# Own rows: eight weight pieces are loaded during the scan, into places that its first eight slots leave

### Which function is being tuned?

```python
_, _, y_x = rwkv_bidir(feats_x, s_cf, s_cb, True)
o_rw = rwkv_out(y_x, feats_x, ...)
# merge_branches: gates, merge and out weights
gates = sigmoid(p[..., OFF_GATE:] + b_gate)
g_na, g_rw = split(gates, 2, axis=-1)
x = x + mod_x[5] * ((g_na * (o_na @ p_na) + g_rw * (o_rw @ p_rw)) @ w_out)
x = x + 0.5 * mod_x[8] * swiglu(modulated_norm(x, norm_ffn2[l], mod_x, 6), ffn2_wg[l], ffn2_wu[l], ffn2_wd[l])
return rmsnorm(x, norm_final)
```

### What was edited?

Eight pieces (all gate weights) are loaded during the scan, four when the first four slots are through and four when the first eight are, each into the places of four slots in kappa, alpha, beta or the values. These eight places are afterwards the phase's ring of raw pieces (8 in place of 7). Gates, modulation rows, gains, token rows and the FFN's inner rows move into other places of the scan's inputs, and the turned rows into those of the own activations. The rows are now loaded behind the first four pieces that the phase itself loads.

```diff
+HOME, HOMES = 4, 2
...
-                act.copy(k.v_tok[:, c], ps[:, V_BANK + c % 2].rearrange("p (t f) -> p t f", f=P)).then_inc(vt_done, 1)
+                act.copy(k.v_tok[c], ps[:, V_BANK + c % 2].rearrange("p (t f) -> p t f", f=P)).then_inc(vt_done, 1)
...
+            for n in range(HOMES):
+                sp.wait_ge(staged_b, 2 * HOME * (n + 1))
+                for p in PAIRS:
+                    sp.wait_ge(w_ready[p], HOME * (n + 1))
+                    sp.wait_ge(st_ready[p], HOME * (n + 1))
+                for j in range(4 * n, 4 * (n + 1)):
+                    sp.dma_start(k.homes[j], k.first_rows[2][j]).then_inc(k.rows_loaded, 16)
...
+ROWS_GATES, ROWS_COLS, ROWS_FF, ROWS_PK = 2 * D // BANK, D // BANK, FT // 2, KT // 2
+def pieces_of_rows(d_gates, d_merge, d_out_w, d_gu, d_down):
+    chunks = [d_gates[n] for n in range(ROWS_GATES)] + [d_merge[n] for n in range(ROWS_COLS)] + [d_out_w[n] for n in range(ROWS_COLS)]
     gu_at, down_at = {}, {}
+    for i in range(ROWS_FF + 1):
+        if i < ROWS_FF:
             gu_at[i] = len(chunks)
+            chunks.append(d_gu[i])
         if i:
             down_at[i - 1] = len(chunks)
+            chunks.append(d_down[i - 1])
     pieces_of, pieces = [], []
     for chunk in chunks:
+        pieces_of.append(range(len(pieces), len(pieces) + chunk.shape[1] // ROWS_PK))
+        pieces += [chunk[:, a:a + ROWS_PK] for a in range(0, chunk.shape[1], ROWS_PK)]
+    return (gu_at, down_at), pieces_of, pieces
...
+    RAW, RING = len(k.homes), 4
+    (gu_at, down_at), pieces_of, pieces = k.first_rows
...
-        kept = KT * NT // (PK * BANK)
-        more = ph.sb("w_raw", [P, RAW - kept, PK, BANK])
-        raw = [k.first[:, n * PK * BANK:(n + 1) * PK * BANK].rearrange("p (t n) -> p t n", n=BANK) for n in range(kept)]
-        raw += [more[:, n] for n in range(RAW - kept)]
+        raw = k.homes
         wh, wl = ph.sb("w_hi", [P, RING, PK, BANK], F32R), ph.sb("w_lo", [P, RING, PK, BANK], F32R)
         own_hi, own_lo = ph.sb("own_hi", [P, KT, CH + 2], F32R), ph.sb("own_lo", [P, KT, CH + 2], F32R)
-        x = ph.sb("x_tok", [P, D])
-        gate = ph.sb("gates", [P, 2 * D])
-        mods = ph.sb("mod_rows", [P, 4, D])
-        gains = ph.sb("gain_rows", [P, 2, D])
+        x = k.spare[2][:, 0:2]
+        gate = k.spare_first[:, 0:2 * D]
+        mods = [k.spare[0][:, 0:2], k.spare[0][:, 2:4], k.spare_first[:, 2 * D:3 * D].rearrange("p (c n) -> p c n", n=BANK),
+                k.spare[2][:, 2:4]]
+        gains = [k.spare[1][:, 2 * r:2 * r + 2] for r in range(2)]
         m = ph.sb("rows", [P, D])
-        th, tl = ph.sb("turned_hi", [P, KT, P], F32R), ph.sb("turned_lo", [P, KT, P], F32R)
-        a = ph.sb("a_rows", [P, 2, H])
+        m2 = m[:].rearrange("p (c n) -> p c n", n=BANK)
+        th, tl = own_hi[:, :, 0:P], own_lo[:, :, 0:P]
+        a = [k.spare_a[:, 2 * n:2 * n + 2] for n in range(2)]
...
             def load(n):
-                if n >= RAW:
-                    sp.wait_ge(lo_done, n - RAW + 1)
+                sp.wait_ge(lo_done, n - RAW + 1)
                 sp.dma_start(raw[n % RAW], pieces[n]).then_inc(loaded[n % RAW], 16)
 
-            load(0)
             for part, buf in enumerate((own_hi, own_lo)):
                 sp.dma_start(buf[:].bitcast(F32), k.d_own[part]).then_inc(own_loaded, 16)
-            load(1)
-            sp.dma_start(gate[:], k.d_bias_rows).then_inc(bias_loaded, 16)
-            for n in range(2, RAW):
+            sp.dma_start(gate, k.d_bias_rows).then_inc(bias_loaded, 16)
+            for n in range(RAW, RAW + 4):
                 load(n)
-            sp.dma_start(x[:], k.d_x_tok).then_inc(rows_loaded, 16)
-            sp.dma_start(mods[:].rearrange("p m d -> p (m d)"), k.d_mod_rows).then_inc(rows_loaded, 16)
-            sp.dma_start(gains[:].rearrange("p m d -> p (m d)"), k.d_gain_rows).then_inc(rows_loaded, 16)
-            for n in range(RAW, N):
+            sp.dma_start(x, k.d_x_tok.rearrange("p (c n) -> p c n", n=BANK)).then_inc(rows_loaded, 16)
+            for r, row in enumerate(mods):
+                sp.dma_start(row, k.d_mod_rows[:, r * D:(r + 1) * D].rearrange("p (c n) -> p c n", n=BANK)).then_inc(rows_loaded, 16)
+            for r, row in enumerate(gains):
+                sp.dma_start(row, k.d_gain_rows[:, r * D:(r + 1) * D].rearrange("p (c n) -> p c n", n=BANK)).then_inc(rows_loaded, 16)
+            for n in range(RAW + 4, N):
                 load(n)
...
                 if q >= RING:
                     act.wait_ge(used, q - RING + 1)
-                act.wait_ge(loaded[q % RAW], 16 * (q // RAW + 1))
+                if q < RAW:
+                    act.wait_ge(k.rows_loaded, 16 * RAW)
+                else:
+                    act.wait_ge(loaded[q % RAW], 16 * (q // RAW))
                 act.copy(wh[:, q % RING], raw[q % RAW]).then_inc(hi_done, 1)
...
-        first_loaded = [whole.enter_context(nc.semaphore(f"{name}_first_loaded")) for name in ("ffn1", "scan")]
+        first_loaded = [whole.enter_context(nc.semaphore(f"{name}_first_loaded")) for name in ("ffn1", "scan", "rows")]
...
+        k.alpha, k.beta = [sb(whole, x, [P, HP, L]) for x in ("alpha", "beta")]
+        v_first = sb(whole, "v_tok_first", [P, HOMES * HOME, HP, P])
+        k.homes = [(a[:, :, n * BANK:(n + 1) * BANK] if a is not None else
+                    v_first[:, n * HOME:(n + 1) * HOME].rearrange("p c u t -> p c (u t)"))
+                   for n in range(HOMES) for a in (k.kappa, k.alpha, k.beta, None)]
+        k.spare = [a[:, :, HOMES * BANK:(HOMES + 1) * BANK] for a in (k.kappa, k.alpha, k.beta)]
+        k.spare_a = k.alpha[:, :, (HOMES + 1) * BANK:]
+        k.spare_first = k.first[:, HP * L:]
+        k.first_rows = pieces_of_rows(w_gate, w_merge, w_out, w_gu, w_down)
         with ExitStack() as rw:
-            k.alpha, k.beta = [sb(rw, x, [P, HP, L]) for x in ("alpha", "beta")]
-            k.v_tok = sb(rw, "v_tok", [P, SLOTS, HP, P])
+            v_rest = sb(rw, "v_tok_rest", [P, SLOTS - HOMES * HOME, HP, P])
+            k.v_tok = [v_first[:, c] for c in range(HOMES * HOME)] + [v_rest[:, c] for c in range(SLOTS - HOMES * HOME)]
```

More of the change, by code:

```diff
@@ L2024, in w_products @@
                     for h in range(2):
-                        mm = pe.matmul(w_of(u)[:, rows_of(h)], kr[:, u, h], k.v_tok[:, i, u, rows_of(h)], start=False,
+                        mm = pe.matmul(w_of(u)[:, rows_of(h)], kr[:, u, h], k.v_tok[i][:, u, rows_of(h)], start=False,
                                        stop=h == 1)
@@ L2045, in state_products @@
                         pe.matmul(at, bket[:, i % 2, u, 0, a:b], usb[:, i % 2, u, a:b], start=True, stop=False)
-                        mm = pe.matmul(at, bket[:, i % 2, u, 1, a:b], k.v_tok[:, i, u, a:b], start=False, stop=True)
+                        mm = pe.matmul(at, bket[:, i % 2, u, 1, a:b], k.v_tok[i][:, u, a:b], start=False, stop=True)
                 mm.then_inc(st_ready[p], 1)
@@ L2103, in _ @@
                             pe.matmul(at[a:b], usb[:, i % 2, u, a:b], ab[:, u, h], start=False, stop=False)
-                            mm = pe.matmul(at[a:b], k.v_tok[:, i, u, a:b], kr[:, u, h], start=False, stop=True)
+                            mm = pe.matmul(at[a:b], k.v_tok[i][:, u, a:b], kr[:, u, h], start=False, stop=True)
                 mm.then_inc(y_ready, 1)
@@ L2127, in own_rows @@
+def pieces_of_rows(d_gates, d_merge, d_out_w, d_gu, d_down):
+    chunks = [d_gates[n] for n in range(ROWS_GATES)] + [d_merge[n] for n in range(ROWS_COLS)] + [d_out_w[n] for n in range(ROWS_COLS)]
     gu_at, down_at = {}, {}
-    for i in range(FF + 1):
-        if i < FF:
+    for i in range(ROWS_FF + 1):
+        if i < ROWS_FF:
             gu_at[i] = len(chunks)
-            chunks.append(d_ffn[0][i])
+            chunks.append(d_gu[i])
         if i:
             down_at[i - 1] = len(chunks)
-            chunks.append(d_ffn[1][i - 1])
+            chunks.append(d_down[i - 1])
@@ L2135, in own_rows @@
     pieces_of, pieces = [], []
     for chunk in chunks:
-        pieces_of.append(range(len(pieces), len(pieces) + chunk.shape[1] // PK))
-        pieces += [chunk[:, a:a + PK] for a in range(0, chunk.shape[1], PK)]
-    N = len(pieces)
+        pieces_of.append(range(len(pieces), len(pieces) + chunk.shape[1] // ROWS_PK))
+        pieces += [chunk[:, a:a + ROWS_PK] for a in range(0, chunk.shape[1], ROWS_PK)]
+    return (gu_at, down_at), pieces_of, pieces
+def own_rows(nc, k, d_out, stored):
+    FF, H, PK = ROWS_FF, BANK // 2, ROWS_PK
+    GATES, COLS2, M0, O0 = ROWS_GATES, ROWS_COLS, ROWS_GATES, ROWS_GATES + ROWS_COLS
+    RAW, RING = len(k.homes), 4
+    (gu_at, down_at), pieces_of, pieces = k.first_rows
+    N, CHUNKS = len(pieces), len(pieces_of)
@@ L2172, in mod @@
         def mod(name):
-            return mods[:, rows_of[name]]
+            return mods[rows_of[name]]
         @block.sync
@@ L2200, in _ @@
         def _(pool):
-            pool.wait_ge(rows_loaded, 16 * 3)
```

(41 more changed lines are left out.)

### Where does the old version spend its time?

How to read it: one execution, slowest core, us unless ns; L and a number is a source line. 1 busy time by engine, 2 the same in 40 slices (tenths; PEclk the granted TensorE clock), 3 DMA queues, 4 the chain that set the end, 5 groups by cost and what they waited for, 6 DMA issues and landing times. The chain is left out here.

```text
span 2168.4 us, 27110 instructions; the slowest of 8 cores (2154.3 to 2168.4 us)
## 1 busy us (share of the span) xinstructions
PE 1814.4 (84%) x11369; PEld 1510.8 (70%) x11369; DVE 1109.9 (51%) x1882; ACT 617.0 (28%) x912; POOL 132.3 (6%) x116
## 2 busy tenths in 40 slices
PE   5999999999999999999988699964168787755786
PEld 2588888888887888888876488762057777644565
DVE  4743443444534434438611256528956666435665
ACT  3611111021111110214412311144244444314554
POOL 0400000000000000000000000002411211001000
PEclk8999999999999999999999899957579999878899
DMA  9331131122221312301111321110000000039692
GB/s 294 109 117 60 57 107 59 68 88 78 88 70 66 118 59 68 97 30 36 44 59 49 106 70 36 68 73 0 0 2 2 2 2 2 6 111 336 230 297 93
DMA packets 43257, 176.39 MB, mean 81 GB/s; under 512 B 6112, under 2 KB 9984, under 8 KB 35712
## 3 DMA queue, kind: packets, MB, share of 16 engines
q1 hardware_dynamic: 43136, 174.66, 24.2%
HBM read 169.10 MB, written 5.54 MB: 81 GB/s over the span
## 5 line engine op out<-in xcount | busy, mean ns | idle before, releaser
L166 PE MATMUL ffn_ps<-h_lo,ffn_w_hi 128*128 128x512 f32 (+1 forms) x1184 | 418.8, 354 | 3.1 <-DVE ffn_w_lo L613 3.1
L167 PE MATMUL ffn_ps<-h_hi,ffn_w_lo 128*128 128x512 f32 (+1 forms) x1184 | 418.0, 353 | 0.0
L168 PE MATMUL ffn_ps<-h_hi,ffn_w_hi 128*128 128x512 f32 (+1 forms) x1184 | 417.5, 353 | 0.0
L166 PEld LDWEIGHTS ffn_ps<-h_lo,ffn_w_hi 128*128 128x128 f32 x1184 | 224.9, 190 | 34.3 <-DVE ffn_w_lo L613 3.4
L168 PEld LDWEIGHTS ffn_ps<-h_hi,ffn_w_hi 128*128 128x128 f32 x1184 | 224.6, 190 | 30.5
L167 PEld LDWEIGHTS ffn_ps<-h_hi,ffn_w_lo 128*128 128x128 f32 x1184 | 224.7, 190 | 30.3 <-issue 0.2
L743 DVE TENSOR_TENSOR ffn_a_whole<-ffn_a_whole,ffn_ps 128x512 f32<-128x512 f32 (+1 forms) x66 | 39.5, 599 | 351.2 <-PE ffn_ps L168 350.0
L756 DVE SCALAR_TENSOR_TENSOR first<-ffn_ps,gate,first 128x512 f32<-128x512 f32 (+1 forms) x264 | 170.5, 659 | 87.1 <-PE ffn_ps L168 87.0
L166 PE MATMUL ffn_ps<-ffn_a_lo,ffn_w_hi 128*128 128x512 f32 (+1 forms) x528 | 189.7, 359 | 19.2 <-DVE first L756 19.0
L167 PE MATMUL ffn_ps<-ffn_a_hi,ffn_w_lo 128*128 128x512 f32 (+1 forms) x528 | 188.1, 356 | 0.0
L168 PE MATMUL ffn_ps<-ffn_a_hi,ffn_w_hi 128*128 128x512 f32 (+1 forms) x528 | 188.0, 356 | 0.0
(11 more groups left out here) (388 smaller groups left out, 3204.7 us busy)
## 6 DMA issues: line engine op xcount, KB each, us to landing
ffn_raw<-in_w_ffn_dram SPq DMA_DIRECT2D x66, 512.0 KB, 4.7
first<-in_w_gu_dram SPq DMA_DIRECT2D x17, 1024.0 KB, 6.2
ffn_squares<-in_w_ada_late_dram SPq DMA_DIRECT2D x32, 512.0 KB, 3.7
row<-in_w_ada_late_dram SPq DMA_DIRECT2D x32, 512.0 KB, 3.7
ada_ada_w<-in_w_ada_dram SPq DMA_DIRECT2D x6, 2048.0 KB, 19.1
projection_raw<-in_w_rw_dram SPq DMA_DIRECT2D x15, 512.0 KB, 5.2
first<-in_w_gate_dram SPq DMA_DIRECT2D x6, 1024.0 KB, 18.8
first<-in_w_down_dram SPq DMA_DIRECT2D x6, 1024.0 KB, 6.7
```

Of the source, the lines that this page charges most:

```text
L166: pe.matmul(out, whi, alo, start=start, stop=False)
L167: pe.matmul(out, wlo, ahi, start=False, stop=False)
L168: return pe.matmul(out, whi, ahi, start=False, stop=stop)
```

### How long did it take before?

| | us |
|---|---|
| median of 3 runs (lowest to highest) | 2173.66 (2173.43 to 2175.52) |
| the profiled execution: its own time | 2170.2 |
| its span (slowest core, 6) | 2168.4 |
| spans of the 8 cores | 2154.3 to 2168.4 |
| last TensorE work of the scan begins | 1919.0 |
| first load of own_rows issued | 1929.9 |
| first product of own_rows | 1941.4 |

### What was predicted before the run?

The prediction took the DMA to bound the kernel where the scan hands over to the own-rows phase. The third gate add 26.5 us earlier and the rest unchanged gave 2173.7 - 26 = 2148 us, between 2140 and 2158.

### What happened to the run time?

Faster: a run takes 0.95% less time than it did.

| | before | after |
|---|---|---|
| median of 10 runs, us | 2174.30 | 2154.15 |
| profiled execution: time, span of the slowest core | 2170.2, 2168.4 (core 6) | 2155.1, 2153.3 (core 7) |
| own rows: first load issued, on that core | 1929.9 | 1935.6 |
| scan, from its first cast to that load: median of 8 cores | 358.4 | 358.4 |
| own rows, from that load to the end: mean of 8 cores | 234.5 (231.6 to 238.5) | 215.1 (214.5 to 217.7) |

The ratio of after to before is 0.9905, 95% interval 0.9883 to 0.9927: the kernel is about 20 us faster. A gate add is the addition of the bias rows to one column of gate products on VectorE; there are four.

What follows compares the result with a forecast made beforehand.

Steps and rivals of the forecast that it cites:

- The main cause: Scan to own-rows hand-over, DMA-bound: moving eight pieces (8.4 MB) into the nearly idle scan removes the 38.45 us gate-piece transfer.
- The arrival of the first gate adds: Own-rows start: activations and bias rows land at 1938.5, first add about 1944, third at 1959.5 after two 7.58 us periods.
- later loads keep up: Own-rows phase: four merge pieces and 3.7 MB of rows land near 1962, before the add needing the rows at 1997.
- The saving of 26.5 us up to the third add: Own-rows phase: the third gate add comes at 1959.5 instead of 1986, 26.5 us earlier.
- The rest of the phase repeats: Own-rows phase, remaining work: unchanged, so the sum is 2173.7 - 26 = 2148 us.
- The loads beside the scan: Scan: the early loads running beside it may give a little of the gain back; no size given.
- The way to end slower: Own-rows queue: 2 KB rows cut it to 200 GB/s, 48.8 MB take 244 us, kernel about 2215 us; slower 0.04.

### Why was the prediction right, but for two sizes?

The forecast was 2148 us (2140 to 2158) where the kernel before took 2174.30 us and the kernel after took 2154.15 us, ratio 0.9905 (0.9883 to 0.9927).

**The main cause.** The gain comes from loading the eight gate pieces early, while the DMA is nearly idle in the scan. In the kernel before its share there was 0.01 (core 6; stretch, length, engines' busy us, PEclk, DMA share, GB/s):

```profile
1580.00:1900.00 320.00, 251.60 (x3644) 226.05 (x3645) 194.31 (x440) 139.61 (x281) 54.72 (x46) 0.95 0.01 2
```

Before, all loads of the own-rows phase began at its start, and the queue was full for over 60 us (on core 1 still 347 GB/s at a DMA share of 0.99 from 57 to 67 us after the start); on core 6 the eighth gate piece came 38.45 us after its issue, and engines waited for it. With the early loads the phase fell from 234.5 to 215.1 us (means of the cores). With the early loads taken out of the changed kernel again, and all else of it kept, the phase took 230.1 us. With the order of the loads changed alone, in the kernel before, it took 231.9 us, and with the early loads but the old order 214.1 us. So early loading is worth 15.0 us in the changed kernel (230.1 to 215.1) and 20.4 us with the old order (234.5 to 214.1, the new places in it); the new order brings 2.6 us without it and nothing that shows beside it (1.0 us longer, with the cores 3.2 us apart).

**The arrival of the first gate adds was right, though another path ended last.** The prediction put the third gate add (VectorE's third addition of bias rows to gate products) 29.6 us behind the phase's first load; the mean of the cores is 30.0 us. Its path to the first add was the landing of activations and bias rows, then two subtractions. The bias rows landed 9.2 us behind the first load (mean), and the two subtractions behind them ended at 13.7. The add came at 14.8, because it waited for TensorE: the first product started when the activations had landed, at 6.6 us, and the 24 products of the first gate column took 8.2 us up to the add (on core 7 the granted clock was 0.50 from 1940 to 1950 us, as they began). The prediction left these products out; that the paths end within 1.1 us of each other is luck. VectorE on core 7 of the kernel after, where the third row is the first add:

```profile
1946.65 2.29 DVE L2239 TENSOR_TENSOR own_w_lo<-beta,own_w_hi 128x2048 fp32r<-128x2048 f32 x1 [4.61 <-DMA first<-in_bias_rows_dram]
1948.86 2.28 DVE L2239 TENSOR_TENSOR own_w_lo<-v_tok_first,own_w_hi 128x2048 fp32r<-128x2048 f32 x1
1952.80 0.69 DVE L2299 TENSOR_TENSOR first<-own_ps,first 128x512 f32<-128x512 f32 x1 [1.66 <-PE own_ps L172]
```

That later loads keep up held too: on every core, behind the load of the own activations the phase's chain holds no transfer.

**The saving of 26.5 us up to the third add was too large.** This is the step that failed most. It set 29.6 us against core 6 of the kernel before, where the add came at 56.0 us and the phase took 238.5 us, the longest of eight; over the cores the add came at 52.0 us (48.8 to 56.0). From mean to mean the saving is 22.0 us. The slowest core of one execution need not be the one with the mean phase, and it need not stay the slowest: counted from each core's own start, the first cast of the scan came between 1564.3 and 1574.5 us on the eight cores before and between 1558.4 and 1577.8 us after, and after the change a core with a late start (1577.2 us) ended last.

**"The rest of the phase repeats" was wrong by 2.6 us.** The prediction took the work behind the third add over unchanged. From the third add to the end the phase took 185.1 us after and 182.5 us before. GpSimd's three operations on the modulation rows used to run while VectorE had little to do or worked on the eighth gate piece; now they run while it splits the first merge pieces, and there a subtraction of 2.29 us took 4.42 us. With the three operations left out the stretch took 181.8 us; with the rows loaded first again, so that they fall on the gate pieces, it took 182.5 us, and the third add came 1.6 us later instead. The Trainium skill, "SBUF — State Buffer", section "Who interferes with whom", states that a VectorE instruction with two SBUF inputs contends with a GpSimd instruction that reads SBUF; the trace agrees, with 4.42 us beside GpSimd's 2.52 us operation and 2.28 us without it.

Sum of the means: 22.0 - 2.6 = 19.4 us in the phase, and 20.15 us between the medians.

**The loads beside the scan cost nothing that shows.** The scan, from its first cast to the phase's first load, took 358.4 us before and after (median of the cores). One core of the kernel after needed 362.7 us; with the early loads taken out of it again one core needed 362.7 us too, so the early loads are not what makes it.

**The way to end slower did not come.** The prediction feared that destinations in rows of 2 KB could pull the queue down to 200 GB/s. It counted all pieces so; three of four land in such rows, and each fourth, in the values, in one row of 8 KB. On core 7 of the kernel after the windows of the phase's start read (stretch, length, engines' busy us, PEclk, DMA share, GB/s):

```profile
1940.00:1950.00 10.00, 5.80 (x14) 4.60 (x15) 5.39 (x3) 4.20 (x3) 0.00 (x0) 0.50 0.98 342
1950.00:1960.00 10.00, 9.92 (x43) 7.77 (x42) 5.84 (x4) 4.24 (x3) 0.00 (x0) 0.99 0.98 303
1960.00:1970.00 10.00, 8.24 (x36) 6.38 (x35) 6.18 (x5) 5.52 (x5) 0.00 (x0) 1.00 1.00 252
1970.00:1980.00 10.00, 7.60 (x32) 5.56 (x31) 6.24 (x4) 6.63 (x5) 6.14 (x2) 1.00 1.05 377
1980.00:1990.00 10.00, 2.19 (x7) 1.91 (x8) 8.13 (x6) 1.58 (x3) 3.60 (x2) 0.71 1.02 383
```

Their mean is 331 GB/s, with one window at 252, beside the 333 of the kernel before. Over all eight cores, from 10 to 50 us behind the first load, the mean is 315 GB/s, and 320 in the kernel before, the DMA share about 1.00 in both. So the shorter rows cost little, if anything, and no engine waited for these pieces.

### What carries over to other kernels?

When a phase starts with a full DMA queue, changing the order of its loads mostly hands the wait on to another piece (10.5 us gained here, 8.0 lost again); taking bytes out of the queue, into an earlier stretch where the DMA is idle, is what shortens it, and buffers of a stage that are used up slot by slot are the place for them. Take the size of such a saving from the mean over the cores, not from the slowest one in the profile. Whatever is moved forward shifts what runs beside it: look which VectorE work the off-path GpSimd operations will then meet.

### What did the runs show of the hardware?

The early loads moved faster than the phase's own loads had. Once a core's burst is under way, slices of about 1 us show some 390 to 474 GB/s on every core but core 1, against 333 GB/s in the phase before (core 6). On core 1 four slices (the 18th to the 21st) show 310 to 377 GB/s, and later ones 397 to 453 GB/s. From 1678 to 1716 us, 40 slices (GB/s), core 0 first and core 1 second:

```profile
GB/s 9 0 0 17 0 0 0 0 0 65 254 397 405 410 410 403 412 418 474 423 302 43 17 0 0 0 17 0 0 0 0 0 0 0 0 0 17 0 0 0
```

```profile
GB/s 0 0 0 0 0 0 9 0 0 0 0 17 0 0 0 2 93 377 356 315 310 371 407 403 412 453 433 397 95 9 17 0 0 0 0 0 0 0 0 0
```

The Trainium skill, "HBM Reference", section "Specifications (TRN2)", gives about 425 GB/s for a core that streams alone and about 358 for each of two that share a domain. The bursts lie around the first figure, and the phase's loads somewhat below the second. Which cores streamed at the same moment is not shown: each core's times count from its own start.
